# Gate and up weights in 4 MB transfers with 32 KB rows, buffers in adjacent pairs

**Profiler page.** How to read it: one execution, slowest core, us unless ns; L and a number is a source line. 1 busy time by engine, 2 the same in 40 slices (tenths; PEclk the granted TensorE clock), 3 DMA queues, 4 the chain that set the end, 5 groups by cost and what they waited for, 6 DMA issues and landing times.

```text
span 1153.8 us, 14713 instructions
## 1 busy us (share of the span) xinstructions
PE 1124.3 (97%) x5942; PEld 502.0 (44%) x5942; DVE 336.1 (29%) x567; ACT 212.4 (18%) x298; POOL 20.6 (2%) x25
## 2 busy tenths in 40 slices
PE   8999999999999999999999999999999999999996
PEld 6998999843333333332333333333333333222232
DVE  4689758452111111111111211111111111111112
ACT  3464434310111010101010110101010101010002
POOL 0020002000000000000000000000000000000000
PEclk9999999999999999999999999999999999999999
DMA  9956544999999999999999999999999999999995
GB/s 308 246 205 254 169 143 174 429 379 407 429 429 428 428 429 428 428 428 428 429 429 429 429 428 427 428 428 430 429 428 429 427 428 427 430 429 428 430 423 225
DMA packets 48049, 442.99 MB, mean 384 GB/s; under 512 B 4729, under 2 KB 8345, under 8 KB 23193
## 3 DMA queue, kind: packets, MB, share of 16 engines
q1 hardware_dynamic: 46440, 439.39, 92.3%
q10 hardware_dynamic: 1584, 3.25, 0.8%
HBM read 441.19 MB, written 1.44 MB: 384 GB/s over the span
## 4 chain that ended last, share of the span: by engine, by line
PE 72%; DMA 20%; DVE 4%; SPq 1%; ACT 1%; issue 1%; DVEq 0%; POOLq 0%; POOL 0%; ACTq 0%
PE psum L918 27%; PE psum L950 17%; DMA qk_silu<-in_w_gu 13%; PE psum L883 5%; DMA hg<-in_w_down 4%; PE psum L898 4%; DMA ring<-in_w_in 2%; PE psum L929 2%; DVE slot_r L1286 2%; PE psum L563 2%; PE psum L570 2%; PE psum L565 2%; PE psum L937 1%; PE psum L892 1%; PE psum L684 1%; PE psum L943 1%
## 5 line engine op out<-in xcount | busy, mean ns | idle before, releaser
L918 PE MATMUL psum<-ring,hT_region 128*64 128x512 f32 x1280 | 285.0, 594 | 6.4 <-DMA ring<-in_w_gu 5.9
L918 PEld LDWEIGHTS psum<-ring,hT_region 128*64 128x64 f32 x1280 | 89.4, 137 | 195.3 <-issue 177.2
L1628 DVE TENSOR_SCALAR hT_region<-psum 128x512 f32<-128x512 f32 x32 | 22.1, 692 | 397.1 <-PE psum L918 397.1
L950 PE MATMUL psum<-hg,hT_region 128*64 128x512 f32 x512 | 118.6, 606 | 3.1 <-DMA hg<-in_w_down 3.1
L950 PE MATMUL psum<-ring,hT_region 128*64 128x512 f32 x512 | 116.9, 599 | 0.5 <-ACT hT_region L1220 0.5
L1218 ACT ACTIVATE x_sb<-hT_region 128x512 f32<-128x512 f32 x32 | 20.1, 630 | 417.1 <-DVE hT_region L1628 417.1
L1566 DVE TENSOR_TENSOR hT_region<-psum,tiny 128x512 f32<-128x512 f32 x32 | 22.1, 692 | 204.4 <-PE psum L892 204.4
L883 PE MATMUL psum<-work,idx_region 128*64 128x512 f32 x256 | 68.8, 617 | 0.0
L1286 DVE TENSOR_TENSOR slot_r<-ring,slot_r 128x2048 fp32r<-128x2048 f32 (+1 forms) x21 | 62.3, 2972 | 22.5 <-ACT slot_r L1060 17.2
L898 PE MATMUL psum<-x_sb,idx_region 64*128 64x512 f32 x264 | 65.6, 615 | 0.7 <-ACT x_sb L1227 0.7
L950 PEld LDWEIGHTS psum<-hg,hT_region 128*64 128x64 f32 x512 | 34.4, 138 | 65.1 <-issue 61.5
(11 more groups left out here) (277 smaller groups left out, 1127.6 us busy)
## 6 DMA issues: line engine op xcount, KB each, us to landing
ring<-in_w_gu SPq DMA_DIRECT2D x79, 2048.0 KB, 25.5
ring<-in_w_down SPq DMA_DIRECT2D x32, 2048.0 KB, 28.6
hg<-in_w_down SPq DMA_DIRECT2D x31, 2048.0 KB, 17.6
qk_silu<-in_w_gu SPq DMA_DIRECT2D x16, 2048.0 KB, 25.8
sig_ab<-in_w_gu SPq DMA_DIRECT2D x16, 2048.0 KB, 24.2
bias_vb<-in_w_gu SPq DMA_DIRECT2D x16, 2048.0 KB, 25.2
ring<-in_w_in SPq DMA_DIRECT2D x12, 1024.0 KB, 5.1
ring<-in_w_in SPq DMA_DIRECT2D x5, 2048.0 KB, 14.9
```

The costliest lines, as they stand in the source:

```text
L918: last = mm(psum[half * 64:half * 64 + 64, b, :], xgT_sb[:, a:a + SLOTS], slot_gu(p, c, b, half)[:, jj], start=(j == 0), stop=(j == NJ - 1 ...
L950: last = mm(psum[half * 64:half * 64 + 64, 2, :], actT_sb[:, a:a + SLOTS], slot4(DOWN_HOME[p][m // 4])[:, m % 4, half * 512:(half + 1) * 5 ...
L1628: v.tensor_scalar(gate_sb, psum[:, 0, :], LIMIT, None, ALU.min).then_inc(gate_ready, 1)
```

**Old kernel.**

| | us |
|---|---|
| median of 3 runs | 1156.23 (1155.82 to 1156.36) |
| the profiled execution's own time | 1155.91 |
| its span | 1153.8 |
| TensorE busy | 1124.3 (97%) |
| VectorE, ScalarE, GpSimd busy | 336.1, 212.4, 20.6 |
| data moved | 442.99 MB, mean 384 GB/s |

**Reference program.**

```python
def expert_block(args):
    toks, e = args
    xb = x_pad[toks]
    gu = xb @ w_gu[e] + b_gu[e]            # 1024 x 2048 weights, 8 MB
    gate, lin = gu[:, :D_FF], gu[:, D_FF:]
    gate = jnp.minimum(gate, SWIGLU_LIMIT)
    lin = jnp.clip(lin, -SWIGLU_LIMIT, SWIGLU_LIMIT)
    act = (lin + 1.0) * gate * jax.nn.sigmoid(SWIGLU_ALPHA * gate)
    return act @ w_down[e] + b_down[e]     # 1024 x 1024 weights, 4 MB
```

**Modification.** Gate and up chunks go in pairs. Chunks 0 and 1, and chunks 2 and 3, of an item lie in adjacent buffers, and one transfer of 4 MB with 32 KB in a row per partition fills a pair (`load_pair`). To that end `sig_ab` and `bias_vb` become the two halves of one tensor `sig_vb`, and the homes are dealt out anew: the four pairs are ring slots 0 and 1, 2 and 3, 4 and 5, and `sig_vb`; ring slot 6, `hg` and `qk_silu` hold down chunks. The semaphores `gu_loaded` and `gu_used` count pairs: TensorE waits for a whole pair before chunk 0 and before chunk 2, and releases it after chunk 1 and after chunk 3. The eleven chunks fetched ahead are still single chunks of 2 MB, in a new order that fits the homes; since two of them share a semaphore, the counts waited for are 32 + 16t. The last item has its first pair in one transfer, chunk 2 alone and chunk 3 in halves. The high part of the last output weights moves from ring slot 1 to slot 4.

```diff
-GU_HOME = [[6, 3, 0, 8], [7, 2, 9, 1]]
-DOWN_HOME = [[4, 10], [5, 10]]
+GU_HOME = [[0, 1, 2, 3], [7, 9, 4, 5]]
+DOWN_HOME = [[6, 8], [10, 8]]
...
+        gu_pair = [[ring[:, 2 * n:2 * n + 2, :].rearrange("p s w -> p (s w)") for n in range(2)],
+                   [sig_vb[:, :], ring[:, 4:6, :].rearrange("p s w -> p (s w)")]]
...
+            def load_pair(e, p, n):
+                src = gu_v[bass.ds(e, 1), :, 4 * n:4 * n + 4, :].rearrange("e p j n -> (e p) (j n)")
+                sp.dma_start(gu_pair[p][n], src).then_inc(gu_loaded[p][n], 16)
...
-            load_gu(0, 0, 1)
-            load_gu(0, 0, 2)
+            load_chunk(0, 0, 0)
+            load_chunk(0, 0, 3)
             sp.wait_ge(yb_ready, 1)
-            load_gu(0, 0, 3)
+            load_down(0, 0, 1)
             sp.wait_ge(merge_mm, NJ // 2)
-            load_down(0, 0, 0)
-            load_down(0, 0, 1)
+            load_chunk(0, 0, 1)
+            load_down(1, 1, 0)
...
-            def reload_gu(e, p, used, chunks=range(4)):
-
-                for c in chunks:
-                    sp.wait_ge(gu_used[p][c], used)
-                    load_gu(e, p, c)
+            def reload_gu(e, p, used, pairs=range(2)):
+
+                for n in pairs:
+                    sp.wait_ge(gu_used[p][n], used)
+                    load_pair(e, p, n)
...
-            reload_gu(e, 1, t, range(3))
-            sp.wait_ge(gu_used[1][3], t)
+            reload_gu(e, 1, t, range(0, 1))
+            sp.wait_ge(gu_used[1][1], t)
+            load_chunk(e, 1, 2)
...
                 for c in range(4):
-                    pe.wait_ge(gu_loaded[p][c], t * 16 + 16)
+                    if c % 2 == 0:
+                        pe.wait_ge(gu_loaded[p][c // 2], t * 16 + 32)
...
-                    last.then_inc(gu_used[p][c], 1)
+                    if c % 2:
+                        last.then_inc(gu_used[p][c // 2], 1)
```

More of the change, by code:

```diff
@@ L164, in build @@
         score = sb("score", S + P)
-        sig_ab = sb("sig_ab", CHUNK)
-        bias_vb = sb("bias_vb", CHUNK)
+        sig_vb = sb("sig_vb", 2 * CHUNK)
+        sig_ab, bias_vb = sig_vb[:, 0:CHUNK], sig_vb[:, CHUNK:2 * CHUNK]
         cst = sb("cst", 4 * P + S + SLOTS + 1 + NE)
@@ L275, in build @@
         wT_ready, wT_mm = sem("wT_ready"), sem("wT_mm")
-        gu_loaded = [[sem(f"gu_loaded{p}{c}") for c in range(4)] for p in range(2)]
-        gu_used = [[sem(f"gu_used{p}{c}") for c in range(4)] for p in range(2)]
+        gu_loaded = [[sem(f"gu_loaded{p}{n}") for n in range(2)] for p in range(2)]
+        gu_used = [[sem(f"gu_used{p}{n}") for n in range(2)] for p in range(2)]
         down0_loaded, down1_loaded = [sem(f"down0_loaded{p}") for p in range(2)], sem("down1_loaded")
@@ L322, in build @@
         moe_dve, gate_mm = sem("moe_dve"), sem("gate_mm")
-        last_gu_loaded = [sem("last_gu_loaded"), gu_loaded[1][3]]
+        last_gu_loaded = [sem("last_gu_loaded0"), sem("last_gu_loaded1")]
         last_down_loaded = [sem("last_down_loaded"), down1_loaded]
@@ L346, in build @@
         UP_FORM = ("p (m n) -> p m n", {"m": 4})
-        out_high_words = [vb_r[:, :], slot_r[slot_of(UP_B)][:, :]]
+        out_high_words = [vb_r[:, :], slot_r[high_slot(UP_B)][:, :]]
         out_low_words = [slot_r[slot_of(OUT0)][:, :], slot_r[slot_of(OUT1)][:, :]]
@@ L387, in _ @@
                 if n == RAW + 2:
-                    sp.wait_ge(w_used[GU_HOME[0][0]], 1)
-                    src = gu_v[0:1, :, 0:2, :].rearrange("e p j n -> (e p) j n")
-                    sp.dma_start(homes[GU_HOME[0][0]].rearrange("p (j n) -> p j n", j=2), src).then_inc(gu_loaded[0][0], 16)
+                    sp.wait_ge(w_used[DOWN_HOME[0][0]], 1)
+                    src = down_v[0:1, :, 0:4, :].rearrange("e p m n -> (e p) m n")
+                    sp.dma_start(slot4(DOWN_HOME[0][0]), src).then_inc(down0_loaded[0], 16)
                 c0 = IN_COLS[ORDER[n]]
@@ L414, in _, with load_chunk @@
                             w_loaded[slot_of(OUT0 + c)], 16)
[L416 removed]
+            def load_chunk(e, p, c):
                 src = gu_v[bass.ds(e, 1), :, 2 * c:2 * c + 2, :].rearrange("e p j n -> (e p) j n")
[L418 removed]
+                sp.dma_start(homes[GU_HOME[p][c]].rearrange("p (j n) -> p j n", j=2), src).then_inc(gu_loaded[p][c // 2], 16)
+            def load_pair(e, p, n):
+                src = gu_v[bass.ds(e, 1), :, 4 * n:4 * n + 4, :].rearrange("e p j n -> (e p) (j n)")
+                sp.dma_start(gu_pair[p][n], src).then_inc(gu_loaded[p][n], 16)
             def load_down(e, p, c):
@@ L424, in _ @@
             sp.wait_ge(half_used[slot_of(UP_A)][1], half_turn(UP_A))
-            load_gu(0, 0, 1)
-            load_gu(0, 0, 2)
+            load_chunk(0, 0, 0)
+            load_chunk(0, 0, 3)
             sp.wait_ge(yb_ready, 1)
-            load_gu(0, 0, 3)
+            load_down(0, 0, 1)
             sp.wait_ge(merge_mm, NJ // 2)
-            load_down(0, 0, 0)
-            load_down(0, 0, 1)
+            load_chunk(0, 0, 1)
+            load_down(1, 1, 0)
             sp.wait_ge(merged_low_ready, NJ // 2)
-            load_gu(1, 1, 0)
+            load_chunk(1, 1, 0)
             sp.wait_ge(w_used[slot_of(OUT0)], turn_of(SPLIT - 1) + 1)
-            load_gu(1, 1, 1)
-            load_gu(1, 1, 2)
+            load_chunk(0, 0, 2)
+            load_chunk(1, 1, 1)
             sp.wait_ge(out_mm, 2 * NT)
-            load_gu(1, 1, 3)
-            load_down(1, 1, 0)
+            load_chunk(1, 1, 2)
+            load_chunk(1, 1, 3)
             for g in range(4):
@@ L466, in _ @@
                 for p in range(2):
-                    reload_gu(t * 2 + (p + 2), p, t + 1, range(0, 2))
+                    reload_gu(t * 2 + (p + 2), p, t + 1, range(0, 1))
                     reload_down1(t * 2 + (p + 1), p, t * 2 + (p + 1))
-                    reload_gu(t * 2 + (p + 2), p, t + 1, range(2, 4))
+                    reload_gu(t * 2 + (p + 2), p, t + 1, range(1, 2))
                     reload_down0(t * 2 + (p + 2), p, t * 2 + (p + 1))
@@ L1002, in _ @@
             for c in range(3):
-                pe.wait_ge(gu_loaded[1][c], t * 16 + 16)
+                if c % 2 == 0:
+                    pe.wait_ge(gu_loaded[1][c // 2], t * 16 + 32)
                 for b in range(2):
@@ L1006, in _ @@
                         last = gate_up(i, 1, c, jj, b)
-                last.then_inc(gu_used[1][c], 1)
+                if c == 1:
+                    last.then_inc(gu_used[1][0], 1)
                 if c == 0:
@@ L1016, in _ @@
             for jj in range(2):
-                pe.wait_ge(last_gu_loaded[jj], t * 16 + 16 if jj else 16)
+                pe.wait_ge(last_gu_loaded[jj], 16)
                 for b in range(2):
@@ L1021, in _ @@
                         last.then_inc(gate_mm, 1)
-            last.then_inc(gu_used[1][3], 1)
+            last.then_inc(gu_used[1][1], 1)
             pe.wait_ge(y_ready, i + 1)
@@ L1628, in item @@
                 v.tensor_scalar(gate_sb, psum[:, 0, :], LIMIT, None, ALU.min).then_inc(gate_ready, 1)
-                dve.wait_ge(gu_used[p][3], t + 1)
+                dve.wait_ge(gu_used[p][1], t + 1)
                 v.tensor_scalar(lin_sb, psum[:, 1, :], LIMIT, -LIMIT, ALU.min, ALU.max).then_inc(moe_dve, 1)
```

**Predicted.** Bound: the weight stream up to item 30's chunk 3, then TensorE's remaining work, the two bounds being nearly equal. 2.1 - 2.3 + 4.6 = +4.4 us gave 1160.6 us (+0.38%); own range 1158.8 to 1162.0, wide range 1156.8 to 1164.5.

**Effect.** The kernel needs nearly the same time, 0.17% more.

The changed kernel takes 1157.93 us (median of 20 runs, 1156.35 to 1159.73) against 1156.15 before (20 runs, 1155.39 to 1156.59). The ratio is 1.0017, 95% interval 1.0011 to 1.0023: 2.0 us slower by the ratio, 1.8 by the medians. Forecast were 1160.6 us and +4.4; 1157.93 lies outside the forecast's own range (1158.8 to 1162.0) and inside the wide one (1156.8 to 1164.5). The profiled execution took 1157.41 us, its span 1155.3.

The account below looks back on a forecast made before the run.

Parts of the forecast that it names:

- start: First reload waits for item 0's chunk 1 too: stream starts 3.40 us later, 1.3 comes back, +2.1 us.
- rate: Weight stream, items 2 to 30: 32 KB rows save 40 ns a pair over 58 pairs, -2.3 us.
- tail: Item 30: chunk 2 and bias matmuls now come behind chunk 3's landing, +4.6 us, paid once.
- rival 1: Stream, items 2 to 30: a 32 KB row is worth far more than the rows show; middle 1157.5 us, chance 0.30.
- new buffers, prefetch order: Eleven chunks fetched ahead at the same moments, only which chunk goes where changes; claimed to cost nothing.
- a bound that I had set aside: Rate of the stream: upper bound 4.0 us if rows are priced by busy shares, 8.6 ns a row.
- three row sizes agree on 4 to 6 ns: Argument against a dearer row, from saturated stretches with 2 KB, 4 KB and 16 KB rows; 5 ns taken.
- My sign of being wrong: Middle of the stream: the forecast is wrong if the rate passes 431 GB/s.
- The other two: Signs of being wrong: no wait at item 30, or SyncE's down transfers from issue to landing in under 6 us.
- Rival 2: Stream: the row is worth nothing, packets come out at 16 KB or bytes alone count; 1162.9 us, chance 0.10.
- Rival 3: Item 30's merged wait, 1.7 us: the clock falls, +1.7 us, 1162.3; chance 0.10 together with the starved queue.
- Rival 4: Steady state: pairs starve the queue, 3.4 us an item, over 50 us; chance 0.10 together with the clock's fall.

Follow-up runs that it names:

- by chunk: Changed kernel's buffers and prefetch order, but every gate/up chunk a 2 MB transfer with 16 KB rows, waited for and released by itself; ratio 1.0002.
- released by pair: Against the kernel with everything by chunk: 2 MB chunks still waited for one by one, but released in pairs; ratio 1.0017.
- waited for by pair: Changed kernel with each pair as two 2 MB transfers with 16 KB rows, waits and releases per pair; ratio 1.0058, 1162.9 us.
- the tail edit: Changed kernel, but item 30's chunks 2 and 3 come as two 2 MB transfers with their own waits; ratio 1.0005, 1156.7 us.

**Why the prediction was right, and where it was off.**

The sign held, and so did each term's place: start, rate and tail act as the prediction had them. The size did not: the time fell outside the forecast's own range, into the band that was given to rival 1, and only the wide range holds it. That the sign held is no luck, since start and tail together (6.4 us) outweigh the row at any price up to 13.8 ns (6.4 over 464 rows), and it costs 10. The sizes, from the ratios times 1156.15 us:

| term | forecast | measured | by |
|---|---|---|---|
| new buffers, prefetch order | 0 | +0.2 | by chunk against before |
| start | +2.1 | +1.7 | released by pair against by chunk |
| tail | +4.6 | +4.7 | waited for by pair against by chunk |
| row | -2.3 | -4.7 | 32 KB rows against 16 KB |
| sum | +4.4 | +2.0 | |

The differences have half-widths of 1 to 1.8 us. The terms are steps between one run and the next, so they add up to the whole by construction and the sum proves nothing. What bears them out are the traces: the late first issue (249.65 against 246.57 us), the tail (58.5 against 53.6 us), the landings (29.22 against 29.37 us an item).

**The mis-sized term is the row.** I priced a row at 5 ns from stretches with 2 KB and 4 KB rows, and a pair at 40 ns; the landings give 0.155 us an item, 78 ns a pair. Nearest to it was a bound that I had set aside, 8.6 ns a row from the busy shares, and even its 4.0 us is a bit low. The fault lies in the stretches, which are 2 to 6 us long and in bursts. All the traces here have the same loads in these stretches, and over them the rate for 2 KB rows goes from 393 to 407 GB/s and for 4 KB rows from 397 to 420:

```profile
90.00:96.00 6.00, 6.00 (x29) 4.95 (x28) 6.00 (x4) 0.00 (x0) 0.00 (x0) 1.00 1.01 403
```

That is the run with 16 KB rows, where before had 420. By the sum of the prediction 403 GB/s would make a row of 4 KB cost 13 ns instead of 4.3. That "three row sizes agree on 4 to 6 ns" was agreement within one trace. To carry one price from small rows to large ones was not shown wrong: from 8 to 32 KB it is one number. Rival 1 was right in direction and reached 10 ns a row, just where it enters the 0.2% band: the measured ratio is in that band. My sign of being wrong, a middle rate over 431 GB/s, came up at 600 to 700 us (432). The other two did not: item 30 has its wait, and a down transfer still takes 17.9 us.

**The rule of the Trainium skill** (DMA: Bandwidth & Descriptors, Why small descriptors are slow (HBM only)) would have given 1.6 us for the row. Measured are 4.7 by the ratios and 4.5 by the landings, so a row's price is near three times the rule's 3.5 ns, and the measurement decides. The page's 256 bytes are said of consecutive descriptors put into one packet; joining rows of 16 KB into one of 32 gained.

**Rival 2** (a row cut at 16 KB) falls by the packet count. **Rival 3**, the clock: no fall in the changed kernel's trace at waits of 1.45 us, nor at 1.61 us earlier on; the 16 KB run has one after 2.30 us, absorbed by the next item as the rival said for middle items. Rather than 1.7, the merged wait is 1.45 us, about the sum of the two before (1.24 + 0.22). In the run with the tail edit item 30's first 48 matmuls take 10.40 us without a break (1089.48 to 1099.88), here with the wait 12.07 (1088.39 to 1100.46). So the break costs 1.67 us, 0.2 more than its bracket shows. **Rival 4**, a starved queue: a down transfer still takes 17.9 us from issue to landing, against 17.6:

```profile
qk_silu<-in_w_down SPq DMA_DIRECT2D x31, 2048.0 KB, 17.9
```

**The start** was priced at 3.4 less 1.3, and the hole closed as said, 366 to 414 GB/s. In the profiled pair, landings of item 30 differ by -3.39 us: 29 x 0.155 = 4.5 from the row, 0.37 of a delay that of these two only the trace of before has ahead of item 30, and 0.3 by which this execution reached the items earlier (the issue that waits for item 0's chunk 1 comes at 249.65 here and at 249.97 there); what is left is a start of +1.8.

What stays open is the scatter. The runs of the changed kernel spread over 3.4 us where those of before lie within 1.2, at clocks of 0.998 or 0.999 throughout. It need not be the edit's: on two of the other chips the kernel before spreads over 3.1 and 3.9 us itself. Part of it may be a late landing near the end: one of the last intervals is 0.37 us too long in the trace of before, 0.70 with 16 KB rows and 0.72 with 8 KB rows in two transfers, and not in the changed kernel's. Its cause isn't known.

**What to carry to other kernels.**

When a transfer stream and an engine bind together, a coarser transfer has two prices that are paid once, here 1.7 and 4.7 us (the stream starts later, and more work is left behind the last landing), and one gain per row; write each as its own term, and count over how many transfers the gain runs. A wait merged at the end can't be undone at one item if the items before wait too: each gives back only its own slack, here 1.7 us of 4.6. Take the price of a row from landings some items apart, not from the rate of a short burst with other rows; and where only a burst is at hand, read the same stretch in several traces first.

**What the hardware showed that was not expected.**

- A row costs its own time far beyond small rows, and from 8 to 32 KB it is one number: 9.5 ns a row going from 8 to 16 KB and 9.7 ns from 16 to 32 KB by the landings (29.67, 29.37 and 29.22 us an item), 9 and 10 ns by the ratios. Why it costs that is open.
- Two transfers over partitions 0 to 63 and 64 to 127 run at 255 GB/s and below, with busy DMA engines; the same bytes over every second partition run at 431 GB/s.
- The number of transfers hardly matters: 32 KB rows in one or in two transfers a pair give the same ratio, 1.0017, and 8 KB rows in two or four 1.0132 and 1.0137.
- The length of TensorE's wait doesn't tell whether the clock falls. It fell after 2.30 us (16 KB rows) and 1.78 us, but not in the 16 KB run after 1.75 and 1.77 us. In the run with 8 KB rows in two transfers it fell after 2.08 us, but not after 2.05 (16 matmuls in 5.33 us, then 3.65):

```profile
463.91 5.33 PE L959 MATMUL psum<-qk_silu,hT_region 128*64 128x512 f32 x16 [2.08 <-DMA qk_silu<-in_w_down]
...
523.26 3.65 PE L959 MATMUL psum<-qk_silu,hT_region 128*64 128x512 f32 x16 [2.05 <-DMA qk_silu<-in_w_down]
```
